# A decoder layer: output projection and middle norm in feature form, raw x transposed first

### Which function is being tuned?

```python
def rmsnorm(x, g):
    y = xf * lax.rsqrt(jnp.mean(xf * xf, -1, keepdims=True) + EPS)
    return (y * g.astype(jnp.float32)).astype(x.dtype)

p = rmsnorm(x, g_pre) @ w_in              # q, kv, gate, z, xbc, dt
mix = jnp.concatenate([attn, ssm], -1) @ w_out
x = x + rmsnorm(mix, g_mix_post)
h = rmsnorm(x, g_ffn_pre)
gp = h @ w_gate
act = jax.nn.gelu(causal_dwconv(full, dw_w, dw_b), approximate=True) * (h @ w_up)
x = x + rmsnorm(act @ w_down, g_ffn_post)
```

### Which lines change?

1. Start. x is loaded by quarters of 512 columns, each after a weight unit of the first tile, and is transposed raw, column by column (`x_transposes`). ScalarE scales with the gain while it writes hT_hi (the four gains are transposed into `small` first), VectorE copies the raw columns to `x_T` and makes hT_lo from PSUM. TensorE uses each column at once for the first feature tile. The squares are summed by ScalarE after that, between the weight units of the second tile; the root is spread over all partitions by five small matmuls (`rs_rows`), and every product that used the norm is multiplied by it when it leaves PSUM: on VectorE in the 24 feature tiles and gates, as a scale on ScalarE in the token tiles. x_T goes to a scratch in HBM, from ScalarE's queue.
2. Output projection in feature form: units of 24 matmuls of 288 columns in eight banks, as in the down projection. ScalarE squares each pair of banks, VectorE then scales them with the gain into `mix_out_T` and adds up the squares. The reload of x_T is issued after the loads of unit 8.
3. Middle norm. Sums over features by matmuls with a column of ones, the root spread by five small matmuls; per column k VectorE computes x2_T, ScalarE x2 * gain twice (rounded as hT_hi, and exact as x2_scaled), GpSimd hT_lo, TensorE transposes x2 back for the residual (ScalarE copies it to x2_rows, SyncE stores it) and uses the column at once for the first gate tile. Squares of x2 are taken beside the first up tile. The inverse root of x2 goes on each gate tile and up tile on VectorE, when they leave PSUM; the loop then has 42 turns.
4. Down projection and tail. ScalarE squares the chunk's banks, VectorE scales with the gain and adds the squares; x2 is loaded within the last chunk. In the tail a row tile needs one operation of VectorE (y * root + x2). The joins after the start and before the gate and up loop no longer make the engines wait.

The core of the diff (declarations, counts and semaphores left out):

```diff
+            def x_columns(j):
+
+                for t, (t0, n) in enumerate(TILES):
+                    src = A["x_prompt"][0, t0:t0 + n, :] if t < 4 else A["x_sample"].rearrange("b t d -> (b t) d")
+                    sp.dma_start(xin[0:n, t, 512 * j:512 * j + 512], src[:, 512 * j:512 * j + 512]).then_inc(slot_loaded[j], 16)
+
...
+                q_unit(0, j)
+                x_columns(j)
...
+                    if c == 0 and k == 8:
+                        sp.wait_ge(phase, 24)
+                        sp.wait_ge(xT_stored, 64)
+                        for j in range(4):
+                            sp.dma_start(x2T[:, 4 * j:4 * j + 4, :], dram(xTd, 512 * j * TOK, [[TOK, 128], [128 * TOK, 4], [1, TOK]])).then_inc(ld_x, 16)
+                        sp.wait_ge(out_stored, 208)
...
+        def out_squares(act, c):
+
+            for f in range(4):
+                if f < 3:
+                    act.wait_ge(out_tile, 3 * c + f + 1)
+                else:
+                    act.wait_ge(pe_unit, U_OUT + KT * (c + 1))
+                if c:
+                    act.wait_ge(sq_added, 4 * (c - 1) + f + 1)
+                act.activation(halves(msq[:, f, :]), ps[:, 2 * f:2 * f + 2, 0:HALF], ACT.Square).then_inc(sq_ready, 1)
...
+            def x_hi(k):
+
+                act.wait_ge(xT_ready, k + 1)
+                act.activation(hT_hi[:, k, :], flat(x_bank(k)), ACT.Copy, scale=gains[:, k:k + 1]).then_inc(hT_hi_done, 1)
...
+            for j in range(4):
+                hi(j)
+                for k in range(4 * j, 4 * j + 4):
+                    x_hi(k)
+            for j in range(4):
+                act.wait_ge(slot_loaded[j], X_LOADS)
+            hi(4)
+            x_square(0)
+            hi(5)
+            x_square(1)
+            x_square(2)
+            hi(6)
+            x_square(3)
+            x_square(4)
+            act.wait_ge(inv_ready, 1)
+            act.activation(rs, rs, ACT.Sqrt).then_inc(rs_ready, 1)
+            hi(7)
+            act.sem_inc(phase, 1)
+            for j in range(4):
+                act.wait_ge(hT_lo_done, 4 * j + 4)
+                act.dma_start(dram(xTd, 512 * j * TOK, [[TOK, 128], [128 * TOK, 4], [1, TOK]]), xTs[:, 4 * j:4 * j + 4, :]).then_inc(xT_stored, 16)
...
+            def x2_rows(k):
+
+                g, c = k // 4, slice(128 * (k % 4), 128 * (k % 4) + 128)
+                act.wait_ge(xT_ready, KT + 2 * NTT + k + 1)
+                act.activation(x2s[g][:, 0:4, c], ps[:, 2, :].rearrange("p (t c) -> p t c", t=4), ACT.Copy)
+                act.activation(x2s[g][0:NS, 4, c], ps[0:NS, 3, 0:128], ACT.Copy).then_inc(x2s_ready, 1)
...
+            for k in range(KT):
+                act.wait_ge(x2_ready, k + 1)
+                if k >= 2:
+                    act.wait_ge(hT_lo_done, KT + 2 * NTT + k - 1)
+                act.activation(x2g[:, k % 2, :], x2T[:, k, :], ACT.Copy, scale=gains[:, 32 + k:33 + k])
+                act.activation(hT_hi[:, k, :], x2T[:, k, :], ACT.Copy, scale=gains[:, 32 + k:33 + k]).then_inc(hT_hi_done, 1)
+                if k:
+                    x2_rows(k - 1)
+                if k in (5, 9, 13):
+                    hi(U_FFN + 2 + k // 4 - 1)
+            x2_rows(KT - 1)
+            hi(U_FFN + 5)
+            for k in range(4):
+                x2_square(k)
+            hi(U_FFN + 6)
+            for k in range(4, 8):
+                x2_square(k)
...
+            for k in range(KT):
+                dve.wait_ge(hT_hi_done, k + 1)
+                dve.tensor_copy(xTs[:, k, :], flat(x_bank(k)))
+                dve.scalar_tensor_tensor(hT_lo[:, k, :], flat(x_bank(k)), gains[:, k:k + 1], hT_hi[:, k, :].bitcast(F32),
+                                         ALU.mult, ALU.subtract).then_inc(hT_lo_done, 1)
...
+                    dve.tensor_scalar(halves(mo[:, m, :]), ps[:, 2 * f:2 * f + 2, 0:HALF], gains[:, 16 + m:17 + m], None, ALU.mult).then_inc(y_evac, 1)
+                    if m == 0:
+                        dve.tensor_copy(msa[:], msq[:, f, :]).then_inc(sq_added, 1)
+                    elif m < 15:
+                        dve.wait_ge(sq_added, m)
+                        dve.tensor_tensor(msa[:], msa[:], msq[:, f, :], ALU.add).then_inc(sq_added, 1)
...
+                ch(dve.tensor_tensor(ps[:, 4:6, 0:HALF], halves(mo[:, k, :]), halves(flat(6)), ALU.mult))
+                dve.tensor_tensor(halves(x2T[:, k, :]), halves(x2T[:, k, :]), ps[:, 4:6, 0:HALF], ALU.add).then_inc(x2_ready, 1)
...
+                dve.tensor_tensor(xr2[:, 2:2 + HALF], ps[:, 0, 0:HALF], rs2b[:, 0:HALF], ALU.mult)
+                dve.tensor_tensor(xr2[:, 2 + HALF:2 + NP], ps[:, 1, 0:NP - HALF], rs2b[:, HALF:NP], ALU.mult)
+                dve.tensor_tensor(x3[:, :, 2:10], ps[:, 1, NP - HALF:HALF].rearrange("p (s c) -> p s c", s=8),
+                                  rs2b[:, NP:TOK].rearrange("p (s c) -> p s c", s=8), ALU.mult).then_inc(g_ready, 1)
+                dve.wait_ge(g_ready, f + 1)
...
+                dve.tensor_tensor(halves(act_f), ps[:, 2:4, 0:HALF], halves(rs2b[:]), ALU.mult).then_inc(up_done, 1)
+                dve.wait_ge(up_done, f + 1)
+                dve.wait_ge(g_act, f + 1)
+                dve.tensor_tensor(act_f, act_f, gl[:], ALU.mult).then_inc(f_ch, 1)
...
+                pool.wait_ge(hT_hi_done, KT + 2 * NTT + k + 1)
+                pool.tensor_tensor(hT_lo[:, k, :], x2g[:, k % 2, :], hT_hi[:, k, :].bitcast(F32), ALU.subtract).then_inc(hT_lo_done, 1)
+                if k in (6, 10, 14):
+                    lo(U_FFN + 2 + k // 4 - 1)
...
+            for k in range(3):
+                x_transposes(k)
+            for k in range(KT):
+                if k % 4 == 0:
+                    pe.wait_ge(lo_done, k // 4 + 1)
+                pe.wait_ge(hT_lo_done, k + 1)
+                i = feat_column(0, k, k // 4 % 2)
+                if k % 4 == 3:
+                    i.then_inc(pe_unit, 1)
+                if k + 3 < KT:
+                    x_transposes(k + 3)
...
-                        o = ps[0:n, t, :]
-                        X = [hT_hi[:, k, t0:t0 + n], hT_lo[:, k, t0:t0 + n]]
-                        W = [w_hi[:, u % 2, :], w_lo[:, u % 2, :]]
-                        pe.matmul(o, X[0], W[0], start=(k == 0), stop=False)
-                        pe.matmul(o, X[1], W[0], start=False, stop=False)
-                        i = pe.matmul(o, X[0], W[1], start=False, stop=(k == KT - 1))
+                            pe.wait_ge(y_evac, 4 * (c - 1) + f + 1)
+                        W = [w[:, u % 2, 128 * f:128 * f + 128] for w in (w_hi, w_lo)]
+                        for x, (wt, mix) in enumerate(((0, hT_hi), (0, hT_lo), (1, hT_hi))):
+                            for h in range(2):
+                                m = pe.matmul(ps[:, 2 * f + h, 0:HALF], W[wt], mix[:, k, HALF * h:HALF * h + HALF],
+                                              start=(k == 0 and x == 0), stop=False, skip_group_check=True)
+                        if k == KT - 1 and f < 3:
+                            m.then_inc(out_tile, 1)
+                    m.then_inc(pe_unit, 1)
...
+            x2_transposes(0)
+            for k in range(KT):
+                if k % 4 == 0:
+                    pe.wait_ge(lo_done, U_FFN + k // 4 + 1)
+                if k + 1 < KT:
+                    x2_transposes(k + 1)
+                pe.wait_ge(hT_lo_done, KT + 2 * NTT + k + 1)
+                i = feat_column(0, k, (U_FFN + k // 4) % 2)
+                if k % 4 == 3:
...
+            feat_tile(2, U_FFN + 4)
+            pe.wait_ge(sq_added, 31)
+            square_sums(0, [xsa[:]])
+            rs_rows2(3)
...
-                dve.scalar_tensor_tensor(yn[0:n, t % 2, :], ps[0:n, b:b + 4, :].rearrange("p b c -> p (b c)"), r, gb3[0:n, :],
-                                         ALU.mult, ALU.mult).then_inc(y_used, 1)
-                dve.wait_ge(y_used, t + 1)
-                dve.tensor_tensor(x2r[0:n, t, :], yn[0:n, t % 2, :], x2r[0:n, t, :], ALU.add).then_inc(fin_y, 1)
+                b = 4 * (t % 2)
+                dve.wait_ge(xT_ready, 2 * KT + 2 * NTT + t + 1)
+                dve.scalar_tensor_tensor(x2r[0:n, t, :], ps[0:n, b:b + 4, :].rearrange("p b c -> p (b c)"), rs[0:n, t:t + 1], x2r[0:n, t, :],
+                                         ALU.mult, ALU.add).then_inc(fin_y, 1)
```

616 lines of the change are left out of this document (321 added, 295 removed).

### Where does the old version spend its time?

The page is one execution under the profiler, slowest core; times in us unless marked ns, Lnnn a source line. Parts: engine busy times, 40 slices in busy tenths (PEclk is TensorE's granted clock), DMA queues, the critical chain, the costliest instruction groups (busy, mean ns, idle before and its releaser), DMA issues.

```text
span 3396.9 us, 55232 instructions
## 1 busy us (share of the span) xinstructions
PE 3112.8 (92%) x21106; PEld 2848.2 (84%) x21106; DVE 971.5 (29%) x1663; ACT 1019.0 (30%) x2087; POOL 1118.6 (33%) x900
## 2 busy tenths in 40 slices
PE   6999998877788788898499999999999999999997
PEld 6999776756675555676499999999999999999996
DVE  2033100016433455100622222222222223434444
ACT  3223222312223266323322222222222223333333
POOL 2444333213000022333343444444343433343341
PEclk8999999957698798999699999999999999999998
DMA  4333223131443700124222222222222222222224
GB/s 129 81 83 82 76 75 107 38 93 38 81 116 124 172 1 2 62 72 148 79 82 83 81 83 80 83 80 83 81 83 81 82 77 81 77 83 75 77 86 151
DMA packets 378664, 284.49 MB, mean 84 GB/s; under 512 B 95021, under 2 KB 321357, under 8 KB 374974
## 3 DMA queue, kind: packets, MB, share of 16 engines
q1 hardware_dynamic: 376552, 274.95, 28.7%
q10 hardware_dynamic: 2016, 8.26, 0.7%
HBM read 264.14 MB, written 27.25 MB: 86 GB/s over the span
## 4 chain that ended last, share of the span: by engine, by line
PE 67%; issue 13%; POOL 5%; DVE 5%; ACT 4%; SPq 3%; DMA 0%; POOLq 0%; DVEq 0%; ACTq 0%
PE ps L1934 16%; PE ps L1500 11%; PE ps L1502 11%; PE ps L1501 11%; POOL w_lo L1381 5%; PE ps L1893 2%; PE ps L1894 2%; PE ps L1895 2%; SPq L423 1%; SPq L488 1%; PE ps L1855 1%; PE ps L1821 1%; ACT scores_p L834 1%; PE ps L1774 1%; ACT pT_prompt L845 1%
## 5 line engine op out<-in xcount | busy, mean ns | idle before, releaser
L1453 POOL TENSOR_TENSOR w_lo<-w_raw,w_hi 128x512 fp32r<-128x512 f32 x580 | 747.5, 1289 | 1191.8 <-ACT w_hi L902 673.8
L1500 PE MATMUL ps<-hT_hi,w_hi 128*128 128x288 f32 x3520 | 1044.1, 297 | 8.6 <-POOL w_lo L1453 5.7
L1501 PE MATMUL ps<-hT_lo,w_hi 128*128 128x288 f32 x3520 | 1040.3, 296 | 0.0
L1502 PE MATMUL ps<-hT_hi,w_lo 128*128 128x288 f32 x3520 | 1036.6, 294 | 0.0
L1500 PEld LDWEIGHTS ps<-hT_hi,w_hi 128*128 128x128 f32 x3520 | 661.4, 188 | 8.9 <-POOL w_lo L1453 5.9
L1502 PEld LDWEIGHTS ps<-hT_hi,w_lo 128*128 128x128 f32 x3520 | 664.9, 189 | 0.0
L1501 PEld LDWEIGHTS ps<-hT_lo,w_hi 128*128 128x128 f32 x3520 | 662.7, 188 | 0.0
L902 ACT ACTIVATE w_hi<-w_raw 128x512 fp32r<-128x512 f32 x344 | 218.3, 635 | 825.7 <-PE ps L1502 825.3
L1381 POOL TENSOR_TENSOR w_lo<-w_raw,w_hi 128x512 fp32r<-128x512 f32 x176 | 232.8, 1323 | 408.3 <-ACT w_hi L660 408.3
L660 ACT ACTIVATE w_hi<-w_raw 128x512 fp32r<-128x512 f32 x242 | 152.6, 632 | 631.5 <-PE ps L1502 224.4
L643 DVE TENSOR_TENSOR act_lo<-ffn_act_T,act_hi 128x576 fp32r<-128x576 f32 x172 | 217.8, 1266 | 338.2 <-ACT act_hi L636 338.2
(11 more groups left out here) (345 smaller groups left out, 3641.4 us busy)
## 6 DMA issues: line engine op xcount, KB each, us to landing
w_raw<-in_ffn_w_gate SPq DMA_DIRECT2D x172, 256.0 KB, 2.8
w_raw<-in_ffn_w_up SPq DMA_DIRECT2D x172, 256.0 KB, 2.8
w_raw<-in_ffn_w_down SPq DMA_DIRECT2D x172, 256.0 KB, 2.8
w_raw<-in_w_in SPq DMA_DIRECT2D x144, 256.0 KB, 2.7
w_raw<-in_w_out SPq DMA_DIRECT2D x64, 256.0 KB, 2.7
xin<-in_x_prompt SPq DMA_DIRECT2D x8, 1024.0 KB, 9.8
w_raw<-in_w_in SPq DMA_DIRECT2D x64, 128.0 KB, 2.5
cmp_rows<-in_cache_kv SPq DMA_DIRECT2D x64, 128.0 KB, 3.2
```

What stands on the lines that cost most here:

```text
L1453: pool.tensor_tensor(w_lo[:, u % 2, :], w_raw[:, u % 4, :], w_hi[:, u % 2, :].bitcast(F32), ALU.subtract).then_inc(lo_done, 1)
L1500: pe.matmul(o, W[0], X[0], start=(k == 0), stop=False)
L1501: pe.matmul(o, W[0], X[1], start=False, stop=False)
L1502: i = pe.matmul(o, W[1], X[0], start=False, stop=(k == KT - 1))
```

### What were the times without the change?

| | us |
|---|---|
| median of 3 runs | 3405.92 |
| lowest, highest | 3395.59, 3409.32 |
| profiled execution, its own time | 3398.64 |
| its span, first to last instruction | 3396.9 |

### What did the forecast say?

TensorE, busy 92% of the span, was taken as the bound, with stretches where it stands still. Start -17, projection -20, middle -26, tail -8 and +2 sum to -69, from 3398.64 to 3330 us; range 3309 to 3362.

### What happened to the run time?

The kernel now needs 1.8% less time.

| | before | after |
|---|---|---|
| median of 4 runs each, us | 3401.53 | 3342.51 |
| lowest, highest | 3395.59, 3409.32 | 3334.31, 3346.54 |
| profiled execution, its own time | 3398.64 | 3346.54 |
| its span | 3396.9 | 3344.4 |

The ratio is 0.9823, 95% interval 0.98 to 0.9846. A second set of 5 runs gave 3339.28 against 3402.98, ratio 0.9818 (0.9798 to 0.9838). The profiled execution of the changed kernel is the slowest of its four runs, so the pair of profiles shows 52.5 us and the medians 59.0 and 63.7. One execution among all that follow, of vector_squares, took 3698.49 us at a mean clock of 0.76; it is left out of the median there.

What follows compares the result with a forecast made beforehand.

Steps and rivals of the forecast that it cites:

- rival (a): Whole kernel: the forecast itself, 3330 us; chance 0.60.
- Start, -17 forecast: Start: tile 2 begins at 53.4 us instead of 70.3, minus 17; worst nothing won, best minus 22.
- so 1.36 us: Start's column loop: VectorE's two 576-wide operations at 0.68 us each take 1.36 us a column.
- Projection, -20 forecast: Output projection: 64 units of 3.24 us, 2 for the clock and 5.4 for boundaries, 214.8 us; bounds 12 and 25.
- Middle, forecast: Middle norm: second gate tile 73 us after the last projection matmul, minus 26; bounds 10 and 34.
- Its cover hides 16 squares and additions: Middle: the first up tile, 12.8 us, covers the squares and additions, 11.5 us of ScalarE.
- Tail, -8 forecast: After the down projection: copy and store end at +40.7 us against 48.4, minus 8; from minus 2 to minus 12.
- Rival (b): Start and middle column loops: the clock stays at 1.2 GHz, 3358 us; chance 0.17.
- (c): Store of x_T or its reload collides with the weights, costing 11 us once, 3341 us; chance 0.10.
- (d): Everything overlaps and waits at the boundaries vanish, 3309 us; chance 0.08.
- (e): Waits only move, at start for the root, in the middle for squares; about 10 us won, 3388; chance 0.03.
- (f): Gate and up loop: VectorE frees the banks late, 86 us lost, 3416 us; chance 0.02.

Runs made afterwards that it cites:

- vector_squares: Changed kernel with nine of the sixteen squares of x2 moved from ScalarE to VectorE: median 3345.56 us, ratio 0.9841 to the kernel before.
- full_rows: Changed kernel with the fifth transpose of each raw column at the start made 128 rows instead of 64: median 3330.87 us, ratio 0.979 to before.
- sums_inside: As vector_squares, with the sums of squares and row products also taken inside the first up tile: median 3339.14 us, ratio 0.9837 to before.

### Why was the prediction right, and where its steps failed?

The forecast was 3330 for the profiled execution, with 3309 to 3362, and 3337 for a median. The profiled execution took 3346.54, 17 us more, and the median is 3342.51, 5.5 us more; rival (a) came. The four changed places gave 63.8 us of the 69. By its own steps:

- **Start, -17 forecast, -10.8 measured.** The failing step is "so 1.36 us" a column, with VectorE as the bound and TensorE below it at "1.3 us at 2.4 GHz". TensorE took 1.63 us and was the bound. The transposes were priced at 0.116 us from a row with tiles of 128 rows; each column here has one of 64 rows between those of 128, and that made 0.73 us of 0.52; the six matmuls took 0.90 and not 0.80. full_rows takes the odd tile away and gives 1.38 us a column with VectorE as the bound, where I had 1.36 for that reason. The loop ended at 40.9 us instead of 36, although it began at 10.7, as forecast ("about 11"; that the first quarter lay there at 10.7 and not at 9 cost nothing). The root came at 53.1 and not at 47, mostly since the loop was longer, and that cost 1.69 us of waiting before the row products; about 1 us is the fall of the clock behind the loop.
- **Projection, -20 forecast, -20.5 measured**, with errors that cancel, so the agreement is partly luck: a unit is 3.20 us and not 3.24 (-2.6), and one chunk even ran at 3.12 (-1.3); the boundaries cost 1.8 us as said (53.0 us between chunks against 51.2); the reload cost about 3.5 us and was forecast at nothing.
- **Middle, forecast: second gate tile 73 us after the last projection matmul; measured 74.2.** ScalarE is the bound, gapless, at 1.97 us and not 2.1 a column. The up tile ended at 62.2 and not at 65.5. What follows failed: from there to the second gate tile it took 12.0 us and not 5.1. "Its cover hides 16 squares and additions" was wrong, 3.58 us of them stood in the open; and the chain behind them took 8.4 us, at a granted clock of 0.62, where its terms were 1, 0.9, 0.9, 0.7 and 1.1. The sums took 2.17 us and not 1, the row products 2.69 and not 0.9. The faster columns gave 3.3 of these 6.9 us back. Nor does 74.2 contain the cold clock that 73 did: the second gate tile then ran at 1.2 GHz until 1660, 4.5 us. The last product at the end of the loop took 1.0 us (TensorE's wait before the down projection 4.7 instead of 3.7).
- **Tail, -8 forecast, -11.0 measured.** The steps are right to 3 us; the last transposes were priced at a rate from colder stretches.
- **Not in the sum:** 7.0 us in the sample attention and 3.8 in the down projection. Both are within the scatter that the runs show, but that all of it is scatter is not shown. The forecast was made against a profile of before that was the better of its two in both (137.5 and 565.2 against 143.5 and 567.6).

**The clock.** From 1603 to 1628 us, with TensorE busy 18.25 of 25 us, the granted clock is 1.00; in the start's loop it is 1.00 from 18.3 us on, that is from the second column's products and the fifth column's transposes. Only the first two to four columns of each loop ran at 1.2 GHz, and the 3.4 us behind the start's loop. Such a fall came in four of the eight profiles with the 64-row tile, twice in one of them, and in none of the four with full rows. Rival (b), 17%, is refuted: both loops cycle through PSUM banks, with gaps of 0.45 to 0.98 us a column in the second, and once the clock had risen it did not fall within them. The Trainium skill, TensorE: Matmul & The Clock Gate, section on PSUM-queue depth-cycling, would lead one to expect the opposite; the trace of after does not agree with it.

```profile
1603.00:1628.00 25.00, 18.25 (x134) 15.82 (x133) 13.46 (x18) 24.08 (x51) 20.02 (x15) 1.00 0.53 174
```

**The other rivals.** (c) came by a third: the reload, about 3.5 of its 11 us. Beside the store of x_T one of ScalarE's conversions waited for its load at 67 us (3.06 us idle, where 2.6 is usual), and TensorE did not stop for it. (d), (e) and (f) did not come; the gate and up loop kept its pace.

Three sums of the prediction are off by 0.2 to 0.5 us in themselves (its terms give 53.2 for 53.4, 219.5 for 219.7, 70.1 for 70.6), which changes nothing.

That the 59 us come from the four places is shown by stages, not by kernels with one part each: the parts share buffers and semaphores, and no run has one of them alone.

### What carries over to other kernels?

Price an operation by a row of its own shape: an odd last tile in a series can cost more than its size, and filling it up to the full size can be faster. Before a sum goes to an engine that is "idle", look at what runs beside it and where its operands lie. Here squares and additions with both operands in SBUF, moved into VectorE's idle 13.9 us, gained nothing; the additions left in their place, with one operand in PSUM, gave 2.4 to 3.1 us. And take two profiles of the kernel before: stages that the change does not touch moved by up to 11 us from one execution to the next.

### What had not been expected of the hardware

- A transpose of a 64-row tile between 128-row ones costs 0.24 us more than one of 128 rows (0.73 in after against 0.49 in full_rows, for five); the trace shows its weight load behind an idle time that no semaphore explains:
```profile
23.55 0.49 PEld L1599 LDWEIGHTS ps<-con,xin 128*128 128x128 f32 x4
24.21 0.13 PEld L1599 LDWEIGHTS ps<-con,xin 64*128 64x128 f32 x1 [0.17 <-issue]
```

- VectorE with two operands in SBUF takes 1.7 to 2.0 us instead of 0.75 beside GpSimd, for 576 columns of fp32; GpSimd's own take about 1.8 instead of 1.4 (5.45 us for three in sums_inside).
- The granted clock of one and the same stage is 0.81 in one execution and 0.89 in another, 148.4 and 137.2 us.
- A chunk of 1032 matmuls takes 3.12 or 3.20 us per 24 of them at a clock of 1.00, execution by execution; so does a chunk of 384 in the projection. This stays unexplained.
